# An expert layer on one core: the weighted rows of one table move from row-by-row gathering to a mix of dense blocks and gathered rows

## The chip, the cores and the metric

The kernel runs on one core of one Trainium2 chip. The metric is the device time of one execution in microseconds. The kernel before took 3014.68 us as the median of three runs (3013.31, 3014.68 and 3020.75).

## The reference

The reference runs three layers over 256 tokens of 2048 numbers each. The change touches only the last one, whose end is an expert layer: each token chooses, for each of 8 heads, 16 of 16,384 experts. An expert is one row of 2048 f32 numbers (8 KB) in a table u and one in a table v. The token's dot with the u row, put through a gelu and multiplied by the softmax weight of the choice, weighs the v row:

```python
def peer_ffn(h, wq, keys, u_tab, v_tab):
    ...
    e = (jnp.take_along_axis(i1, ci // PEER_TOPK, axis=-1) * N_KEYS
         + jnp.take_along_axis(i2, ci % PEER_TOPK, axis=-1))
    gate = jax.nn.softmax(sc, axis=-1)
    ...
        a = jnp.einsum('nd,nhkd->nhk', xb, jnp.take(u_tab, eb, axis=0))
        w = (gb * jax.nn.gelu(a.astype(jnp.float32))).astype(xb.dtype)
        return jnp.einsum('nhk,nhkd->nd', w, jnp.take(v_tab, eb, axis=0))
...
        x_lat = x_lat + m_lat[5] * peer_ffn(hf, peer_wq[l], peer_keys[l], peer_u[l], peer_v[l])
    return rmsnorm(x_lat, norm_final)
```

The number of an expert is 128 times the key chosen on one side plus the key chosen on the other. The first side so names one of 128 blocks of 128 rows of a table, and the second side the row in it. Together a token's 8 heads choose 128 rows, and 256 tokens make 32,768 choices.

## The kernel before

Five engines run their own programs, written out by hand, and meet at semaphores: TensorE (PE), VectorE (DVE), ScalarE (ACT), GpSimd (POOL, which issues the gathers) and SyncE (SP, which issues plain loads). Up to about 1720 us the kernel computes the first two layers, the mixers of the third and the choice of experts for the first 128 tokens. The dense products there split each f32 matrix into a high and a low part (ACT makes `hi`, DVE makes `raw_lo`) and sum three fp32r products of 512 columns (L491, L492, L493).

The expert stage then goes through the tokens one at a time:

- POOL gathers the token's 128 rows of u into `u_ring` (4 buffers, L2537) and those of v into `v_ring` (5 buffers, L2544). Each gather moves 128 rows of 8 KB, 1 MB. A u gather waits until DVE has read the token four before; a v gather waits until PE has multiplied the token five before.
- PE copies the token's own 2048 numbers to all 128 partitions: `row_half` makes two bf16 products of 512 columns for each half of the row, from three bf16 parts of it (L2564), into banks 0 to 3 of PSUM.
- DVE multiplies the gathered u rows by the copied row and sums along it, 1024 columns at a time (L2655). One number for each expert stands in a column at the end. A half of a row is spread anew only when DVE has read the same half of the token before.
- ACT applies gelu (L2621) and multiplies by the softmax weight (L2623) into `column`, a stationary operand that is zero but for one column.
- PE multiplies the gathered v rows by this column in four f32 products of 512 columns (`pair_of` and `product`, L2570). Each is two passes in the trace, and each writes the full 128 rows of a bank in banks 4 to 7; the column's place sets which row of the bank the token's sum goes to.

While the first 128 tokens are worked on, DVE also chooses the experts of the other 128 (`choose_later_dve`), between dots. After token 127 the four banks are copied away (`mixture`) and the second 128 tokens go through them; the final norm of the first 128 is done beside them. The last norm (L2694 to L2720) for the second half of the tokens and the store of it stand at the end.

## Time and profile before

| | us |
|---|---|
| median of three runs | 3014.68 |
| the profiled execution | 3012.53 |
| its span in the trace | 3010.6 |
| first dot starts | 1726.20 |
| last dot ends | 2992.3 |

The span is the time between the first and the last instruction of the profiled execution; 1.9 us of its own time lie outside. Over the span PE is busy 93% of the time, DVE 66%, ACT 37% and POOL 18%, and its mean granted clock is 0.984 of full speed. The gathers of the expert stage are the work of one queue, filled by POOL; every transfer runs on the same 16 DMA engines.

### The profile page before, as it was taken

The page shows a single profiled execution, that of the slowest core. Times are in us where ns is not written, and L with a number is a line of the kernel's source. Part 1 is how long each engine was busy: PE and PEld are TensorE (multiplying, and loading weights), DVE is VectorE, ACT ScalarE, POOL GpSimd, SP SyncE. Part 2 cuts the span into 40 slices and gives each one's busy share as a digit, 9 for nine tenths or more (in the row PEclk, how much of TensorE's full clock was granted, in tenths as well). Part 3 has the DMA queues.
Part 4 walks back from the last instruction along what each step waited for, and adds up shares of the span by engine and source line. Part 5 has one row for each costly group of instructions (what it writes and reads, how often), then busy time and mean ns, then how long its engine had stood idle before and what let it go on. Part 6 is the DMA issues. An engine that isn't in the chain of part 4 may idle for free.

```text
span 3010.6 us, 31121 instructions
## 1 busy us (share of the span) xinstructions
PE 2805.4 (93%) x10726; PEld 1815.1 (60%) x10726; DVE 1986.8 (66%) x3602; ACT 1113.5 (37%) x2312; POOL 553.1 (18%) x629
## 2 busy tenths in 40 slices
PE   8999999999999999998889699999998989999997
PEld 6888887888887788876678433333333333333333
DVE  7788778888788867775866855555644554444445
ACT  5556555555556666444446311111111111111111
POOL 1000000000000000000000133333433443333332
PEclk9999999999999999997999899999999999999999
DMA  8666777777677866891364699999999999999997
GB/s 265 216 217 216 216 239 254 256 248 241 218 266 267 279 198 214 283 371 40 106 211 142 192 427 427 427 427 427 427 427 427 427 427 427 427 427 427 427 427 307
DMA packets 231664, 925.09 MB, mean 307 GB/s; under 512 B 19122, under 2 KB 19714, under 8 KB 152658
## 3 DMA queue, kind: packets, MB, share of 16 engines
q0 software_dynamic: 88208, 638.99, 51.5%
q1 hardware_dynamic: 139042, 270.57, 28.2%
q10 hardware_dynamic: 4258, 13.55, 1.4%
q8 instruction: 85, 1.39, 0.2%
q14 instruction: 71, 0.58, 0.1%
HBM read 916.75 MB, written 6.29 MB: 307 GB/s over the span
## 4 chain that ended last, share of the span: by engine, by line
PE 44%; DMA 39%; DVE 11%; ACT 2%; issue 2%; DVEq 1%; ACTq 0%; POOL 0%; POOLq 0%
DMA u_ring<-in_peer_u,idx 35%; PE bank L491 13%; PE bank L493 13%; PE bank L492 13%; DVE u_ring L2655 5%; DMA v_ring<-in_peer_v,idx 2%; DVE raw_lo L481 2%; DMA raw<-in_w_in 1%; DVE acc L564 1%; PE bank L876 1%; ACT hi L475 1%; PE bank L860 0%; PE bank L1505 0%; DMA raw<-in_w_out 0%; PE bank L2570 0%
## 5 line engine op out<-in xcount | busy, mean ns | idle before, releaser
L2570 PE MATMUL bank<-v_ring,column 128*128 128x512 f32 x2048 | 983.9, 603 | 105.5 <-DMA v_ring<-in_peer_v,idx 105.5
L2655 DVE CUSTOM_DVE_ANT_0 u_ring<-u_ring,bank 128x1024 f32<-128x1024 f32 x512 | 605.2, 1219 | 615.7 <-DMA u_ring<-in_peer_u,idx 615.2
L481 DVE TENSOR_TENSOR raw_lo<-raw,hi 128x512 fp32r<-128x512 f32 x1008 | 660.2, 692 | 230.0 <-ACT hi L475 224.5
L475 ACT ACTIVATE hi<-raw 128x512 fp32r<-128x512 f32 x1008 | 601.5, 628 | 434.4 <-PE bank L493 255.4
L2570 PEld LDWEIGHTS bank<-v_ring,column 128*128 128x128 f32 x2048 | 368.1, 189 | 509.1 <-issue 447.3
L491 PE MATMUL bank<-hi,xt_hi 128*128 128x512 f32 x1632 | 655.8, 402 | 19.5 <-DVE raw_lo L481 19.2
L492 PE MATMUL bank<-raw_lo,xt_hi 128*128 128x512 f32 x1632 | 638.5, 391 | 0.0
L493 PE MATMUL bank<-hi,xt_lo 128*128 128x512 f32 x1632 | 638.5, 391 | 0.0
L2621 ACT ACTIVATE act_out<-act_in,act_half 128x1 f32<-128x1 f32 x256 | 75.3, 294 | 1072.2 <-DVE act_half L2655 1063.6
L2537 POOL DMA_INDIRECT u_ring<-in_peer_u,idx x256 | 246.8, 964 | 719.2 <-DVE act_half L2655 680.2
L491 PEld LDWEIGHTS bank<-hi,xt_hi 128*128 128x128 f32 x1632 | 308.2, 189 | 92.5 <-DVE raw_lo L481 20.8
L493 PEld LDWEIGHTS bank<-hi,xt_lo 128*128 128x128 f32 x1632 | 307.7, 189 | 65.5
L492 PEld LDWEIGHTS bank<-raw_lo,xt_hi 128*128 128x128 f32 x1632 | 308.3, 189 | 59.9
L505 POOL DMA_DIRECT2D ada_ring<-in_ada_w x86 | 45.6, 531 | 1352.5 <-DVE acc L564 1146.7
L564 DVE SCALAR_TENSOR_TENSOR acc<-ada_ring,c_col,acc 128x2048 f32<-128x2048 f32 x112 | 263.4, 2352 | 17.6 <-DMA ada_ring<-in_ada_w 7.4
L2544 POOL DMA_INDIRECT v_ring<-in_peer_v,idx x256 | 241.5, 943 | 80.5 <-issue 77.8
L2564 PE MATMUL bank<-rows_kept,one_row 96*128 96x512 bf16 x768 | 229.8, 380 | 1.8 <-DVE act_in L2655 1.0
L2564 PEld LDWEIGHTS bank<-rows_kept,one_row 96*128 96x128 bf16 x768 | 75.0, 98 | 222.3 <-issue 154.8
L491 PE MATMUL bank<-hi,h_r 128*128 128x512 f32 x256 | 103.0, 402 | 3.3 <-DVE x L782 3.3
L493 PE MATMUL bank<-hi,h_r 128*128 128x512 f32 x256 | 100.1, 391 | 0.0
L492 PE MATMUL bank<-raw_lo,h_r 128*128 128x512 f32 x256 | 99.9, 390 | 0.0
L2564 PE MATMUL bank<-row_ring,one_row 96*128 96x512 bf16 x256 | 78.5, 389 | 5.8 <-DVE act_in L2655 5.7
(449 smaller groups left out, 2004.3 us busy)
## 6 DMA issues: line engine op xcount, KB each, us to landing
ada_ring<-in_ada_w POOLq DMA_DIRECT2D x86, 1024.0 KB, 6.5
raw<-in_w_in_ab SPq DMA_DIRECT2D x128, 512.0 KB, 3.8
raw<-in_w_in_c SPq DMA_DIRECT2D x128, 512.0 KB, 4.1
raw<-in_w_in SPq DMA_DIRECT2D x120, 512.0 KB, 4.0
raw<-in_w_out_ab SPq DMA_DIRECT2D x32, 512.0 KB, 4.1
raw<-in_w_out_c SPq DMA_DIRECT2D x32, 512.0 KB, 4.4
raw<-in_w_out SPq DMA_DIRECT2D x32, 512.0 KB, 4.5
raw<-in_peer_wq SPq DMA_DIRECT2D x32, 512.0 KB, 3.7
```

Source lines behind the costliest of these rows:

```text
L475: act.activation(hi[:, c % HI, :], raw[d % RAW][:, c % KC, :], ACT.Copy).then_inc(hi_ready, 1)
L481: dve.tensor_tensor(raw_lo[d % RAW][:, c % KC, :], raw[d % RAW][:, c % KC, :], hi[:, c % HI, :].bitcast(F32), ALU.subtract).then_inc(lo_sp ...
L491: pe.matmul(o, a_hi, b_hi, start=kk == 0, stop=False, skip_group_check=True)
L492: pe.matmul(o, a_hi, b_lo, start=False, stop=False, skip_group_check=True)
L493: last = pe.matmul(o, a_lo, b_hi, start=False, stop=kk == K - 1, skip_group_check=True)
L564: done = dve.scalar_tensor_tensor(o, ada_tile(i), c_col[:, v, k:k + 1], so_far, ALU.mult, ALU.add)
L2537: pool.indirect_dma_start(u_ring[:, n % RING, :], None, A["peer_u_2"][0], bass.IndirectOffsetOnAxis(ap=idx[:, n:n + 1], axis=0)).then_inc( ...
L2544: pool.indirect_dma_start(v_ring[m % VRING][:, :], None, A["peer_v_2"][0], bass.IndirectOffsetOnAxis(ap=idx[:, m:m + 1], axis=0)).then_inc ...
L2564: last = pe.matmul(bank[:, 2 * hf + b, :], wide(one_row[0:3 * BATCH, i:i + 1], [3 * BATCH, P]), rows[:, c:c + 512], start=True, stop=True)
L2570: return pe.matmul(bank[:, 4 + c, :], column[:, m % ZRING, P - 1 - m % P:2 * P - 1 - m % P], v_ring[m % VRING][:, c * N:(c + 1) * N], star ...
L2621: act.activation(act_out[:, j:j + 1], act_in[:, j:j + 1], ACT.Gelu_apprx_tanh, bias=act_half[:, j:j + 1])
L2655: dve.tensor_tensor_reduce(u, u, bank[:, 2 * hf:2 * hf + 2, :].rearrange("p b n -> p (b n)"), 1.0, 0.0, ALU.mult, ALU.add, (act_in, act_ha ...
```

## The change

The u rows of all 256 tokens are gathered first, and all dots are made before any v row is multiplied. The v table is then treated in two ways:

- **Dense blocks.** Blocks 72 to 127 of the table (56 of 128) are loaded whole, 1 MB each, by SP into two buffers (`v_raw`). ACT and DVE split each into a high and a low part, and PE multiplies it by a matrix of weights with a column for each token: 3 fp32r products for each of 4 column chunks and each of 2 halves of the tokens, 24 a block and 1344 in all. The weights of all choices in those blocks are laid out during the dots: for each token ACT makes two one-hot matrices from the chosen keys (`mark`, four operations and a drain), weighs one of them (`weigh`), PE multiplies one by the other into a 128x56 matrix of the token (`place`), and ACT takes four tokens' matrices at a time to `placed_w` (`take`).
- **Gathered rows.** The rows of the other 72 blocks are still gathered token by token, into 8 buffers. From the ninth gather on, `bounds_check` leaves out the rows whose number is in a dense block, and their weight in `column` is zero. Four tokens are multiplied together (`four`): 16 f32 products with a stationary operand of 32 columns, which write to four different quarters of the partitions of a bank. `column_of` fixes which tokens share a four. The 64 fours stand between the first 54 blocks, mostly one behind each, and ten times two.

The order of both is written out, as `VALUES` and `fours_after`. The last two blocks go chunk by chunk, and the final norm of all 256 tokens stands at the end. The new kernel's lines are numbered anew, so the same step has another line there.

On POOL, before, the first gathers of the expert stage stand so (`column` is the stationary operand, cleared first):

```order
L2530 MEMSET column_222 128x1536
L2537 DMA u_ring_227<-in_peer_u_2,idx_216 128x2048 x2
L2544 DMA v_ring0_228<-in_peer_v_2,idx_216 128x2048
L2537 DMA u_ring_227<-in_peer_u_2,idx_216 128x2048
L2544 DMA v_ring1_229<-in_peer_v_2,idx_216 128x2048
L2537 DMA u_ring_227<-in_peer_u_2,idx_216 128x2048
L2544 DMA v_ring2_230<-in_peer_v_2,idx_216 128x2048
```

and in the changed kernel:

```order
L2576 MEMSET column_234 128x512
L2583 DMA u_ring_238<-in_peer_u_2,idx_216 128x2048 x256
L2568 DMA v_ring0_239<-in_peer_v_2,idx_216 128x2048
L2568 DMA v_ring1_240<-in_peer_v_2,idx_216 128x2048
L2568 DMA v_ring2_241<-in_peer_v_2,idx_216 128x2048
L2568 DMA v_ring3_242<-in_peer_v_2,idx_216 128x2048
L2568 DMA v_ring4_243<-in_peer_v_2,idx_216 128x2048
L2568 DMA v_ring5_244<-in_peer_v_2,idx_216 128x2048
L2568 DMA v_ring6_245<-in_peer_v_2,idx_216 128x2048
L2568 DMA v_ring7_246<-in_peer_v_2,idx_216 128x2048
L2573 COPY column_234<-w_gathered_235 128x1 x9
```

All 256 u gathers now stand ahead of the first v gather; behind them eight v gathers follow each other, and from then on the copy of a token's weights into `column` stands ahead of each.

On PE, before, a stretch near the end of the expert stage, with a copied row (L2564) and the product with v rows (L2570) by turns, reads:

```order
L2570 MATMUL bank<-v_ring4_232,column_222 128x512 x2
L2564 MATMUL bank<-rows_kept_224,one_row_218 128x512 x2
L2570 MATMUL bank<-v_ring0_228,column_222 128x512 x2
L2564 MATMUL bank<-rows_kept_224,one_row_218 128x512 x2
L2570 MATMUL bank<-v_ring0_228,column_222 128x512 x2
L2564 MATMUL bank<-rows_kept_224,one_row_218 128x512 x2
```

In the changed kernel no product with v rows stands among the copied rows any more. Behind the last of them, the end of a dense block (L2674, L2675, L2676) and the beginning of a four (L2662) reads:

```order
L2674 MATMUL bank<-w_hi_249,vw_hi_251 128x512
L2675 MATMUL bank<-w_lo_250,vw_hi_251 128x512
L2676 MATMUL bank<-w_hi_249,vw_lo_252 128x512
L2662 MATMUL bank<-v_ring0_239,column_234 32x512
L2662 MATMUL bank<-v_ring1_240,column_234 32x512
L2662 MATMUL bank<-v_ring2_241,column_234 32x512
L2662 MATMUL bank<-v_ring3_242,column_234 32x512
```

The full-width products with single tokens are gone. Products of 32 columns for four tokens, from four buffers, follow each other on the four quarters of one bank, and dense products stand around them.

The core of the diff:

```diff
...
-RING, VRING, ZRING = 4, 5, 6
+RING, VRING = 4, 8
+DENSE = 56
+FIRST_DENSE = NK - DENSE
...
+        def column_of(n):
+            return n // P * P + n % 4 * 32 + n % P // 4
+        def fours_after(b):
+            last = S // 4 if b >= DENSE - 2 else (b + 1) * (S // 4) // (DENSE - 2)
+            return range(b * (S // 4) // (DENSE - 2), last) if b < DENSE - 2 else []
...
+        VALUES = [(b, c) for b in range(DENSE - 2) for c in range(4)] + [(b, c) for c in range(4) for b in (DENSE - 2, DENSE - 1)]
...
+            def gather_v(m, bound):
+                i = column_of(m)
+                pool.indirect_dma_start(v_ring[m % VRING][:, :], None, A["peer_v_2"][0], bass.IndirectOffsetOnAxis(ap=idx[:, i:i + 1], axis=0),
+                                        **bound).then_inc(v_landed[m % VRING], 16)
+            def weigh(m):
+                i = column_of(m)
+                pool.tensor_copy(column[:, m % VRING, 31:32], w_gathered[:, i:i + 1]).then_inc(weight_made, 1)
...
-                for m in ([n - 1] if n else []) + ([n] if n == S - 1 else []):
-                    if m == 2:
-                        pool.wait_ge(gate_multiplied, 1)
-                    if m >= VRING:
-                        pool.wait_ge(pair_multiplied, read(m - VRING))
-                    pool.indirect_dma_start(v_ring[m % VRING][:, :], None, A["peer_v_2"][0],
-                                            bass.IndirectOffsetOnAxis(ap=idx[:, m:m + 1], axis=0)).then_inc(v_landed[m % VRING], 16)
...
+            pool.wait_ge(idx_ready, 2)
+            for m in range(VRING):
+                if m == 4:
+                    pool.wait_ge(half_spread, 2 * S)
+                gather_v(m, {})
+            pool.wait_ge(w_masked, 1)
+            pool.drain()
+            for m in range(VRING):
+                weigh(m)
+            for m in range(VRING, S):
+                pool.wait_ge(four_multiplied, (m - VRING) // 4 + 1)
+                weigh(m)
+                gather_v(m, dict(bounds_check=FIRST_DENSE * NK - 1, oob_is_err=False))
...
+        def values_sp(sp):
+            table = A["peer_v_2"][0].rearrange("(b p) d -> b p d", p=P)
+            for b in range(DENSE):
+                if b < 2:
+                    sp.wait_ge(halves_read, 2 * (S - 3 + b))
+                else:
+                    sp.wait_ge(lo_split, CHUNKS + 4 * (b - 1))
+                if b == 1:
+                    sp.wait_ge(halves_read, 2 * (S - 2))
+                sp.dma_start(v_raw[b % 2][:, :], table[FIRST_DENSE + b]).then_inc(w_landed[b % 2], 16)
...
+            def place(n):
+                if n % 4 == 0 and n >= 8:
+                    pe.wait_ge(weights_taken, n // 4 - 1)
+                pe.wait_ge(one_hot, n + 1)
+                pe.matmul(bank[:, 4 + n // 4 % 2, (n % 4) * DENSE:(n % 4 + 1) * DENSE], hot_side1[:, n % 4, :], hot_side0[:, n % 4, :],
+                          start=True, stop=True).then_inc(placed, 1)
...
-            for n in range(S - 2):
-                row_half(n + 2, 0)
-                pair_of(n, 0)
...
+                row(n + 2)
+                place(n)
...
+            def four(f):
+                for m in range(4 * f, 4 * f + 4):
+                    pe.wait_ge(v_landed[m % VRING], 16 * (m // VRING + 1))
+                pe.wait_ge(weight_made, 4 * f + 4)
+                for c in range(4):
+                    for q in range(4):
+                        m = 4 * f + q
+                        i = m % P // 4
+                        last = pe.matmul(bank[32 * q:32 * q + 32, 4 * (m // P) + c, :], column[:, m % VRING, 31 - i:63 - i], v_ring[m % VRING][:, c * N:(c + 1) * N],
+                                         start=False, stop=True, skip_group_check=True)
+                last.then_inc(four_multiplied, 1)
...
+            for s, (b, c) in enumerate(VALUES):
+                pe.wait_ge(vw_low, b + 1)
+                pe.wait_ge(lo_split, CHUNKS + s + 1)
+                for t in range(T):
+                    o = bank[:, 4 * t + c, :]
+                    a_hi, a_lo = vw_hi[:, b % 2, t * P:(t + 1) * P], vw_lo[:, b % 2, t * P:(t + 1) * P]
+                    pe.matmul(o, a_hi, w_hi[:, s % 4, :], start=b == 0, stop=False, skip_group_check=True)
+                    pe.matmul(o, a_hi, w_lo[:, s % 4, :], start=False, stop=False, skip_group_check=True)
+                    last = pe.matmul(o, a_lo, w_hi[:, s % 4, :], start=False, stop=True, skip_group_check=True)
+                last.then_inc(chunk_multiplied, 1)
+                if c == 3:
+                    for f in fours_after(b):
+                        four(f)
...
+            def take(g):
+                act.wait_ge(placed, 4 * g + 4)
+                t = 4 * g // P
+                act.activation(placed_w[t][:, :, 4 * g - t * P:4 * g - t * P + 4], bank[:, 4 + g % 2, 0:4 * DENSE].rearrange("p (j c) -> p c j", j=4),
+                               ACT.Copy).then_inc(weights_taken, 1)
+            def mark(n):
+                at_ = slice(n, n + 1)
+                if n >= 4:
+                    act.wait_ge(placed, n - 3)
+                act.activation(apart1[:, n % 2, :], count128[:, :], ACT.Abs, scale=-1.0, bias=side_t[1][:, at_])
+                act.activation(apart0[:, n % 2, :], count128[:, FIRST_DENSE:], ACT.Abs, scale=-1.0, bias=side_t[0][:, at_])
+                act.drain()
+                act.activation(hot_side1[:, n % 4, :], apart1[:, n % 2, :], ACT.Relu, scale=neg_gate_t[:, at_], bias=gate_t[:, at_])
+                act.activation(hot_side0[:, n % 4, :], apart0[:, n % 2, :], ACT.Relu, scale=-1.0, bias=1.0)
...
+                act.activation(act_all[:, n:n + 1], act_in[:, j:j + 1], ACT.Gelu_apprx_tanh, bias=act_half[:, j:j + 1])
...
-                act.activation(column[:, n % ZRING, P - 1:P], act_out[:, j:j + 1], ACT.Copy, scale=gate_t[:, n:n + 1]).then_inc(weight_made, 1)
+                act.activation(hot_side0[:, n % 4, :], hot_side0[:, n % 4, :], ACT.Copy, scale=act_all[:, n:n + 1]).then_inc(one_hot, 1)
...
+            def weights(b):
+                if b >= 2:
+                    act.wait_ge(chunk_multiplied, PRE + CHUNKS + 4 * b - 4)
+                for t in range(T):
+                    last = act.activation(vw_hi[:, b % 2, t * P:(t + 1) * P], placed_w[t][:, b, :], ACT.Copy)
+                last.then_inc(vw_high, 1)
...
+                act.wait_ge(w_landed[b % 2], 16 * (LOADS[b % 2] + b // 2 + 1))
+                if s >= 4:
+                    act.wait_ge(chunk_multiplied, PRE + CHUNKS + s - 3)
+                act.activation(w_hi[:, s % 4, :], v_raw[b % 2][:, c * N:(c + 1) * N], ACT.Copy).then_inc(hi_ready, 1)
...
+            dve.wait_ge(one_hot, S)
+            dve.scalar_tensor_tensor(w_gathered[:, :], side_t[0][:, :], float(FIRST_DENSE), act_all[:, :], ALU.is_lt, ALU.mult)
+            dve.drain()
+            dve.tensor_tensor(w_gathered[:, :], w_gathered[:, :], gate_t[:, :], ALU.mult).then_inc(w_masked, 1)
...
+                dve.wait_ge(hi_ready, PRE + CHUNKS + s + 1)
+                dve.tensor_tensor(w_lo[:, s % 4, :], v_raw[b % 2][:, c * N:(c + 1) * N], w_hi[:, s % 4, :].bitcast(F32), ALU.subtract).then_inc(lo_split, 1)
...
+        def add_dve(dve, c):
+            cols = slice(c * N, (c + 1) * N)
+            dve.wait_ge(chunk_multiplied, PRE + CHUNKS + chunk_done(c))
+            if c == 0:
+                dve.wait_ge(four_multiplied, S // 4)
+            for t in range(T):
+                dve.tensor_tensor(xe[t][:, cols], bank[:, 4 * t + c, :], m_row[1][:, cols], ALU.mult)
+            dve.drain()
+            for t in range(T):
+                dve.tensor_tensor(x[:, t, cols], x[:, t, cols], xe[t][:, cols], ALU.add).then_inc(last_added, 1)
...
```

## Rows read from the trace of the kernel before

**Rows 1.** Page, 40 slices of 75 us: GB/s moved

```profile
...
GB/s 265 216 217 216 216 239 254 256 248 241 218 266 267 279 198 214 283 371 40 106 211 142 192 427 427 427 427 427 427 427 427 427 427 427 427 427 427 427 427 307
...
```

**Rows 2.** Busy time by stretch of the expert stage, in us (instructions)

```profile
core 0: us, PE busy (x) PEld busy (x) DVE busy (x) ACT busy (x) POOL busy (x), PEclk, DMA share, GB/s
1700.00:1750.00 50.00, 28.16 (x66) 10.22 (x65) 32.16 (x97) 9.47 (x17) 16.02 (x17) 0.69 0.86 295
1726.00:2271.00 545.00, 498.82 (x1315) 200.17 (x1316) 295.41 (x613) 72.53 (x226) 211.13 (x223) 0.99 1.01 427
2271.00:2992.00 721.00, 659.60 (x1741) 264.93 (x1739) 351.17 (x590) 91.97 (x297) 272.46 (x285) 1.00 1.00 424
```

**Rows 3.** Waits, 1760 to 2960, DVE for DMA: us in total, times, longest

```profile
...
DVE u_ring L2655 <- DMA u_ring<-in_peer_u,idx: 581.0, 238, 4.7
...
```

**Rows 4.** Timeline at the stage's start: start, us, engine, line, operation [idle before]

```profile
...
1718.79 0.31 ACT L2478 ACTIVATE gate_f<-gate_f 128x128 f32<-128x128 f32 x1 [10.61 <-DVEq L2424]
...
1726.20 1.22 DVE L2655 CUSTOM_DVE_ANT_0 u_ring<-u_ring,bank 128x1024 f32<-128x1024 f32 x1 [5.22 <-DMA u_ring<-in_peer_u,idx]
...
1728.92 1.22 DVE L2655 CUSTOM_DVE_ANT_0 u_ring<-u_ring,bank 128x1024 f32<-128x1024 f32 x1
...
1730.06 1.22 DVE L2655 CUSTOM_DVE_ANT_0 u_ring<-u_ring,bank 128x1024 f32<-128x1024 f32 x1
...
1730.20 1.04 PE L2564 MATMUL bank<-row_ring,one_row 96*128 96x512 bf16 x2 [0.54 <-DVE act_in L2655]
...
```

**Rows 5.** The dots (L2655) alone on DVE, 1726 to 2271

```profile
1726.00:2271.00 545.00, 263.22 (x444) 0.99 1.01 427
```

**Rows 6.** Page, costliest groups: busy us, mean ns of one, idle before

```profile
...
L2570 PE MATMUL bank<-v_ring,column 128*128 128x512 f32 x2048 | 983.9, 603 | 105.5 <-DMA v_ring<-in_peer_v,idx 105.5
...
```

**Rows 7.** Timeline of one token at full clock

```profile
...
2199.94 1.88 PE L2570 MATMUL bank<-v_ring,column 128*128 128x512 f32 x4
...
2202.49 0.29 ACT L2621 ACTIVATE act_out<-act_in,act_half 128x1 f32<-128x1 f32 x1 [4.20 <-DVE act_half L2655]
...
2202.66 0.94 POOL L2537 DMA_INDIRECT u_ring<-in_peer_u,idx  x1 [2.68 <-DVE act_half L2655]
...
2202.85 0.29 ACT L2623 ACTIVATE column<-act_out,gate_t 128x1 f32<-128x1 f32 x1
...
2204.37 0.60 PE L2564 MATMUL bank<-rows_kept,one_row 96*128 96x512 bf16 x2
...
```

**Rows 8.** Timeline of a dense stretch before: first and ninth fp32r product, and the copies

```profile
...
1099.83 0.39 PE L491 MATMUL bank<-hi,xt_hi 128*128 128x512 f32 x1
...
1100.71 0.63 ACT L475 ACTIVATE hi<-raw 128x512 fp32r<-128x512 f32 x1 [0.67 <-PE bank L493]
...
1101.38 0.69 DVE L481 TENSOR_TENSOR raw_lo<-raw,hi 128x512 fp32r<-128x512 f32 x1 [0.61 <-ACT hi L475]
...
1101.65 0.39 PE L493 MATMUL bank<-hi,xt_lo 128*128 128x512 f32 x1
...
```

**Rows 9.** Timelines from 464.2 to 464.500, to 464.526 and to 464.560, line L1058

```profile
...
464.47 0.13 PEld L1058 LDWEIGHTS bank<-folded,fold 128*32 128x32 f32 x4 [0.17 <-issue]
...
464.47 0.22 PE L1058 MATMUL bank<-folded,fold 128*32 128x16 f32 x4
...
464.47 0.16 PEld L1058 LDWEIGHTS bank<-folded,fold 128*32 128x32 f32 x8 [0.17 <-issue]
...
464.47 0.26 PE L1058 MATMUL bank<-folded,fold 128*32 128x16 f32 x8
...
```

**Rows 10.** Timeline of the end

```profile
...
2992.24 0.08 DVE L2655 DVE_READ_ACCUMULATOR2_ANT act_half<- 128x1 f32 x1
...
2996.09 0.69 DVE L2706 TENSOR_TENSOR xe<-bank,m_row 128x512 f32<-128x512 f32 x1 [3.77 <-PE bank L2570]
...
3003.60 0.16 DVE L2713 TENSOR_REDUCE small<-small 128x1 f32<-128x4 f32 x1
...
3006.23 1.56 SPq L2817 DMA_DIRECT2D out<-x  x3
...
```

241 lines of the change are left out of this document (118 added, 123 removed).

## Prediction

> **What bounds the kernel now.** I read the slices of the page first. From 1726 us to nearly the end DMA moves 427 GB/s in every slice [rows 1], with TensorE at full clock [rows 2]. The waits say who is late: DVE stands 581 of these 1200 us waiting for gathered u rows [rows 3]. A token needs 128 rows of u and 128 of v at 8 KB, 2.097 MB, and at 427 GB/s that is 4.91 us. The stage's 1266 us are 256 such tokens and a little. So the expert stage ends when its 537 MB have been moved. PE comes next: 498.82 us busy of 545 [rows 2], and no more than a tenth is to be won while it does the same work.
>
> **The bytes.** I worked out the reference's choice of experts for its own inputs: 19,037 of the 32,768 chosen rows lie in blocks 0 to 71. With the eight gathers that bring all their rows 19,467 rows of v are gathered, 159.5 MB, and 56 blocks bring 58.7 MB. So 218.2 MB of v are moved in place of 268.4. The saving is 50 MB, 118 us at 427 GB/s. But u and v are no longer moved at the same time, so each half now has its own limit, and I sum by halves.
>
> **First half: u and dots.** DMA needs 2.456 us for a token (1.049 MB at 427 GB/s). DVE's two dots start 1.14 us apart [rows 4], 2.28 a token. A half of the copied row is written, handed over and read before it is written again: at full clock 0.60 [rows 7] + 0.14 (a dot ends at 1730.06, the copy starts at 1730.20) + 1.22 = 1.96, at low clock, as in the first copies, 1.04 + 0.14 + 1.22 = 2.40 [rows 4]. The clock of the copies in the new kernel can't be read here (0.69 in the rows of 1700 to 1750 [rows 2], full later), so I take the slower 2.40. That hides under 2.456, and so costs nothing where DMA is late.
>
> In the first 111 tokens (to 2271, where that number ended before) DVE also chooses the experts of the second half: 295.41 - 263.22 = 32.2 us in 169 instructions [rows 2, 5], with 0.07 us of drain between one and the next (ScalarE's gap from 2202.78 to 2202.85 [rows 7]) 44 us. Before this lay in DVE's idle time; now there is none: 111 x 2.40 + 44 = 310 us, above DMA's 273. The other 145 tokens go at DMA's pace, 356 us. With 3 us for the first block loads among the last gathers the last dot ends at 1726.2 + 310 + 356 + 3 = 2395. From below: DVE at 2.28 without drains, 285, gives 2367.
>
> ScalarE's work for a token grows from two operations to six, two drains and a quarter of a copy. Its 128x128 operation took 0.31 [rows 4], 128x1 with a pointer 0.29 [rows 7]: 6 x 0.30 + 2 x 0.07 + 0.08, about 2.0 us. That is hidden below 2.40. The 128x56 and 128x128 forms with a pointer for scale or bias are not in the trace; they lie between these rows and 0.63 for a 128x512 copy [rows 8]. I take the near end; the far one is a rival. The placing product on PE is two short passes in the time that v's four left free.
>
> **Second half: PE.** After the last dot 4 us go by until the first dense product (weights, a take, a split). A dense product comes every (1101.65 - 1099.83) / 8 = 0.2275 us [rows 8], so 1344 take 305.8 us. ScalarE's four copies a block and two small ones (3.1 us) and DVE's four subtractions (3.4 us) lie beside the block's 5.46 us; without that cover PE would wait by the difference, none here.
>
> A four is 16 f32 products of two passes. A full-width pass costs (1.88 - 0.60) / 3 = 0.427 us: four passes in 1.88 us, the last of them as long as one pass takes by itself, 0.603 [rows 6, 7]. What four quarters cost side by side must come from the one place that does the like, with 16 moving columns: L1058, four products into the four quarters of a bank, each with moving data of its own [rows 9]. By 464.500 four loads and four passes have begun, by 464.526 the other four loads, by 464.560 the other four passes. So all four quarters begin their first pass before the first begins its second, though the products are issued one after the other. I read it as four groups going side by side: a chunk costs 2 x 0.427, a four 8 x 0.427 = 3.41, and 0.25 for the change of form (the wait ahead of L1058's loads is 0.17; once and twice that are the ends). 64 x 3.66 = 234 us. Serially it would be 64 x 16 x 0.854 = 874 us.
>
> The Trainium skill speaks against this reading: "TensorE: Matmul & The Clock Gate", Part 3 (Packing small matmuls), says that matmuls start and end strictly in program order, so that the second pass of a quarter would hold up the first of the next. Rows 9 show the first passes of later quarters ahead of it; by the rule a four would cost 7.1 us, by the rows 3.66. It is the first rival below.
>
> **Second half: the gathers.** 218.2 MB at 427 GB/s are 511 us, PE's work 540. That would be hidden if the 16 DMA engines had equal shares. They have not, since rows are left out at random. For a four 18.6 rows per engine remain on the mean; of three ways of dealing 128 partitions to 16 engines the busiest has 21.4, 23.0 or 24.6 rows, averaged over two neighbouring fours as the ring of 8 buffers allows. A row costs an engine 4.91 / 16 = 0.307 us. With 23.0 and 7 rows of the dense block a period (56 blocks for 64 fours, 8 rows each, is 7) the busiest engine needs 9.20 us. PE needs 3.66 + 0.875 x 5.46 = 8.44. The difference, 0.76 x 64, is 49 us of waiting in front of the fours. The ends are 0 (PE at 8.44 hides 20.5 rows, so equal shares) and 80 (24.6 rows). POOL's four copies and gathers, 4 x (0.3 + 0.94 + 0.3) = 6.2 us [rows 7], fit into the period.
>
> The Trainium skill, "DMA: Bandwidth & Descriptors", The descriptor swizzle, gives each engine two runs of four partitions; by that deal the busiest has 23.0 rows, an estimate that agrees with the middle I took, and no run here shows the deal.
>
> **Tail.** From 3003.60 to the end of the span 7.0 us, before it 2.3 for the last chunk [rows 10], and about 4 for the other 128 tokens, whose norm lay beside dots and now is here: 13.3.
>
> **The sum.** 2395 + 4 + 305.8 + 234 + 49 + 13.3 = 3001 of span, against 3010.6. With 1.9 outside it is 3003 against the profiled execution's 3012.5; the median of the runs lies 2.2 above that, so 3006. The 118 us saved on DMA are given back: 37 in the first half, which takes 666 us where DMA would need 629, and 82 in the second, 593 for 511. The 9 us that are left are a rest of such sums. A measurement of this kernel can tell some 0.3%, 9 us, from no change: this forecast is no change, at its edge.
>
> **The rivals.**
> - *The quarters overlap only by two.* Each quarter's second pass holds the next quarter's first, or four streams of 512 columns share what 16 columns did not strain: 0.427 us a product, 437 us in place of 218. PE's period becomes 11.9 us, the 49 us of waiting vanish: 3006 + 219 - 49 = 3176, slower. For: rows 9 show only 16 columns. Against: the order of the starts in them. It decides as soon as a four costs more than about 4.7 us (4.42 is hidden by the busiest engine, and 18 us in 64 fours are past the limit of no change).
> - *Serial after all*: 874 for 218, 3006 + 656 - 49 = 3613. Against: L1058's eight passes begin within 0.09 us, below the time of one 512-column pass.
> - *ScalarE sets the pace of the dots.* At 2.8 us a token (0.42 for each of the forms not seen) 256 x 2.8 = 717 in place of 666: 3057; at 2.9, 3082.
> - *Rows left out still cost a transfer*: 268 + 59 MB, 766 us after the dots, 3180. That would be the change not doing what it says.
> - *The gathers are always there*, through a better spread than the busiest engine tells: no wait, 3006 - 49 = 2957, faster.
>
> **Chances.** Four groups side by side, rows left out free, dots at 2.4: 0.77, with a range of its own from 2957 (no wait) to 3060 (80 for 49 of waiting, 25 for slower dots). The faster rival is the lower part of it, 0.15 of the 0.77. ScalarE 0.07, overlap by two 0.10, left-out rows 0.04, serial 0.02. Within the main case half lies below 3006, a fourth within 0.3% of 3014.7, a fourth above: faster 0.38, same 0.18; slower 0.21 + 0.23 = 0.44. A range from 2955 to 3110 leaves out 0.16 above and little below.
>
> **What will show it.** The last dot at 2395, DVE in the first 111 tokens without waits and afterwards waiting for DMA; ScalarE at 2.0 us a token. Dense products 0.2275 us apart; a four in 3.4 to 3.7 us, its 32 passes in two rounds of four a chunk. In front of fours, waits for gathered rows of 0.8 us on the mean, with DMA below 427 GB/s on average. Wrong it would be by fours of 7 us, by dots at over 2.6 us, or by DMA time that does not fall with the rows left out.

## The result, and the profile after

The changed kernel took 3105.07 us as the median of four runs (3096.73 to 3108.24), the kernel before, beside it, 3016.83 (3013.31 to 3020.75). The ratio is 1.0279, with a 95% interval from 1.0262 to 1.0297: slower by 2.8%. The forecast was 3006, no change at its edge. The profiled execution took 3108.24 us, 104 us of span more than the sum of the prediction (3105.3 against 3001).

The page of the changed kernel, its span, the clock and the bytes in 40 slices of 78 us, and the group of the fours (busy us, mean ns, idle before it):

```profile
...
span 3105.3 us, 37558 instructions
...
PEclk9999999999999999987999555555555799999999
...
GB/s 263 212 215 230 217 227 261 237 257 242 240 254 257 282 172 245 344 203 7 241 134 171 314 402 400 363 379 418 416 406 404 323 343 333 319 322 336 339 314 233
...
L2662 PE MATMUL bank<-v_ring,column 128*32 128x512 f32 x2048 | 254.8, 641 | 100.1 <-DMA v_ring<-in_peer_v,idx 75.7
...
```

Against [rows 1] the line of bytes has two parts now. From the 24th slice the dots run with 363 to 418 GB/s, below the 427 of before, and with the clock at 0.5, which is the 1.2 GHz level. From the 32nd slice on the gathers of v run with 314 to 343 GB/s only. The group L2662 answers to L2570 in [rows 6]: 984 us of PE's passes have become 255, but PE stands 100 us idle ahead of them.

The two halves as stretches, in the columns of [rows 2]:

```profile
core 0: us, PE busy (x) PEld busy (x) DVE busy (x) ACT busy (x) POOL busy (x), PEclk, DMA share, GB/s
2090.00:2370.00 280.00, 259.34 (x659) 102.78 (x659) 259.84 (x441) 203.00 (x686) 102.12 (x110) 0.50 1.00 411
2470.00:2950.00 480.00, 417.47 (x2510) 231.71 (x2508) 129.81 (x246) 119.27 (x245) 230.88 (x381) 0.96 0.90 332
```

The second half is the surprising one. PE is busy 417 of 480 us, DMA moves 332 GB/s where 427 could be moved, and both wait for something. The view of waits, from the first dense product to the end, says for whom PE waits (total, times, longest):

```profile
...
PE bank L2662 <- DMA v_ring<-in_peer_v,idx: 75.7, 35, 6.8
...
POOL column L2573 <- issue: 27.8, 1, 27.8
...
PE bank L2662 <- POOL column L2573: 24.3, 2, 19.4
...
```

Where before DVE waited for gathered rows 238 times [rows 3], it is now PE, 35 times. Another wait is new: POOL's copies (L2573) stand 27.8 us once, with nothing named as their releaser, and that is passed on to PE for 19.4 us. It is at the start of the second half. The timeline there, in the columns of [rows 4]:

```profile
...
2413.61 1.05 POOL L2568 DMA_INDIRECT v_ring<-in_peer_v,idx  x1 [0.30 <-issue]
...
2416.00 0.77 PE L2674 MATMUL bank<-w_hi,vw_hi 128*128 128x512 f32 x1 [2.37 <-DVE w_lo L2784]
...
2442.43 1.01 POOL L2573 COPY column<-w_gathered 128x1 f32<-128x1 f32 x8 [27.76 <-issue]
...
2443.11 5.86 PE L2662 MATMUL bank<-v_ring,column 128*32 128x512 f32 x32 [19.36 <-POOL column L2573]
...
```

The last of the first eight gathers is issued at 2413.61. The next thing that POOL has to do is its drain (L2591) and the copies of weights, and these begin at 2442.43. By the events of landing the last of the eight gathers landed at 2440.48, so the drain ended only when they had all landed. Dense block 0 is done by 2424, and the first four starts with the copies. It takes 5.86 us.

One turn of the loop in the steady state (PE's loads and passes, POOL's copies and gathers):

```profile
...
2532.41 0.16 PEld L2662 LDWEIGHTS bank<-v_ring,column 128*32 128x32 f32 x8 [0.35 <-issue]
...
2532.87 0.13 PEld L2662 LDWEIGHTS bank<-v_ring,column 128*32 128x32 f32 x4 [0.30 <-issue]
...
2533.30 0.13 PEld L2662 LDWEIGHTS bank<-v_ring,column 128*32 128x32 f32 x4 [0.30 <-issue]
...
2532.41 3.64 PE L2662 MATMUL bank<-v_ring,column 128*32 128x512 f32 x32
...
2536.15 0.18 POOL L2573 COPY column<-w_gathered 128x1 f32<-128x1 f32 x1 [3.39 <-PE bank L2662]
...
2541.00 1.02 POOL L2568 DMA_INDIRECT v_ring<-in_peer_v,idx  x1 [0.15 <-issue]
...
2542.28 3.64 PE L2662 MATMUL bank<-v_ring,column 128*32 128x512 f32 x32 [0.56 <-DMA v_ring<-in_peer_v,idx]
...
2552.07 3.64 PE L2662 MATMUL bank<-v_ring,column 128*32 128x512 f32 x32 [0.46 <-DMA v_ring<-in_peer_v,idx]
...
2561.88 6.20 PE L2662 MATMUL bank<-v_ring,column 128*32 128x512 f32 x32 [6.17 <-DMA v_ring<-in_peer_v,idx]
...
```

Two things are to be seen. First, a four takes 3.64 us, and its loads come in rounds of four, 0.46 and 0.43 us apart: four quarters go side by side, as [rows 9] were read. Second, how buffers come round. The four of 2532.41 ends at 2536.05 and gives its four buffers free. POOL starts at 2536.15 and issues the last of their four gathers at 2541.00. PE takes these buffers up at 2552.07, after a wait of 0.46 for them. From one use to the next of the same buffers 19.66 us go by, for two fours: 9.83 us each, where PE has work for 8.4.

The end, with the last product, the first step of the norm and its last write:

```profile
...
3088.11 0.39 PE L2676 MATMUL bank<-w_hi,vw_lo 128*128 128x512 f32 x1
...
3095.47 0.16 DVE L2821 TENSOR_REDUCE small<-small 128x2 f32<-128x8 f32 x1 [0.82 <-ACTq L2805]
...
3097.40 3.81 DVE L2829 SCALAR_TENSOR_TENSOR x<-x,small,last_w 128x1024 f32<-128x1024 f32 x4
...
```

The last product ends at 3088.5 and the span at 3105.3: 16.8 us.

Where the 104 us are, against the sum: the first dot starts 10.3 later (1736.5 for 1726.2; the code ahead of it is the same, and over the profiles of this study it starts anywhere from 1720.1 to 1736.5). The dots take 675.7 for 669 (+6.7). From the last dot to the last product it is 676.4 for 593 (+83.6). The tail takes 16.8 for 13.3 (+3.5). So it is the second half that has to be explained.

### The profile page after: what moved, and what is told of

Read it like the earlier page. It is cut to its first block, busy times and chain, and to the rows that moved or that the text cites. A ratio compares the mean times of both kernels' runs of the same rounds, so it can differ in the third digit from the quotient of the medians.

```text
span 3105.3 us, 37558 instructions
## 1 busy us (share of the span) xinstructions
PE 2831.2 (91%) x12586; PEld 1918.7 (62%) x12586; DVE 2156.8 (69%) x3948; ACT 1595.3 (51%) x3738; POOL 616.4 (20%) x885
## 4 chain that ended last, share of the span: by engine, by line
PE 44%; DVE 16%; issue 13%; DMA 13%; POOL 9%; ACT 2%; DVEq 1%; POOLq 1%; ACTq 0%
PE bank L508 13%; PE bank L510 13%; PE bank L509 12%; DMA u_ring<-in_peer_u,idx 10%; DVE u_ring L2752 10%; POOL v_ring L2568 7%; POOL column L2573 2%; DVE raw_lo L498 1%; POOLq L2591 1%; DMA raw<-in_w_in 1%; PE bank L893 1%; DVE acc L581 1%; ACT hi L492 1%; PE bank L877 0%; PE bank L1522 0%
## 5 line engine op out<-in xcount | busy, mean ns | idle before, releaser
L2784 DVE TENSOR_TENSOR w_lo<-v_raw,w_hi 128x512 fp32r<-128x512 f32 x224 | 154.4, 692 | 488.1 <-ACT w_hi L2743 488.0
L2629 PE MATMUL bank<-rows_kept,one_row 96*128 96x512 bf16 x768 | 397.5, 621 | 50.8 <-DVE act_in L2752 28.9
L2743 ACT ACTIVATE w_hi<-v_raw 128x512 fp32r<-128x512 f32 x224 | 140.9, 631 | 503.1 <-PE bank L2676 503.1
L2662 PE MATMUL bank<-v_ring,column 128*32 128x512 f32 x2048 | 254.8, 641 | 100.1 <-DMA v_ring<-in_peer_v,idx 75.7
L2568 POOL DMA_INDIRECT v_ring<-in_peer_v,idx x256 | 260.5, 1018 | 70.1 <-issue 67.2
L2637 PEld LDWEIGHTS bank<-hot_side,hot_side 128*128 128x128 f32 x512 | 172.0, 337 | 95.8 <-issue 69.6
L2662 PEld LDWEIGHTS bank<-v_ring,column 128*32 128x32 f32 x2048 | 70.4, 117 | 255.9 <-issue 255.9
L2629 PEld LDWEIGHTS bank<-rows_kept,one_row 96*128 96x128 bf16 x768 | 51.3, 112 | 254.6 <-DVE act_half L2752 193.2
L2674 PE MATMUL bank<-w_hi,vw_hi 128*128 128x512 f32 x448 | 181.7, 406 | 2.4 <-DVE w_lo L2784 2.4
L2675 PE MATMUL bank<-w_lo,vw_hi 128*128 128x512 f32 x448 | 175.7, 392 | 0.0
```

The costliest lines, as they stand in the source:

```text
L2568: pool.indirect_dma_start(v_ring[m % VRING][:, :], None, A["peer_v_2"][0], bass.IndirectOffsetOnAxis(ap=idx[:, i:i + 1], axis=0), **bound) ...
L2629: last = pe.matmul(bank[:, 2 * hf + b, :], wide(one_row[0:3 * BATCH, i:i + 1], [3 * BATCH, P]), rows[:, c:c + 512], start=True, stop=True)
L2662: last = pe.matmul(bank[32 * q:32 * q + 32, 4 * (m // P) + c, :], column[:, m % VRING, 31 - i:63 - i], v_ring[m % VRING][:, c * N:(c + 1) ...
L2674: pe.matmul(o, a_hi, w_hi[:, s % 4, :], start=b == 0, stop=False, skip_group_check=True)
```

## The experiments

Three theories stood at the start. *Drain*: POOL's drain holds up the first copies of weights. *Pairs*: ten times two fours follow each other, and the second has no time to be filled. *Engines*: the 16 DMA engines set the period, by unequal shares (the prediction's) and by left-out rows that still cost a transfer. After the first four runs came *loop*: a ring of two fours can't be refilled in the time of two periods, however they are spread. The number that tells them apart is the period T, the time between the starts of two fours. It is read from the row of the line: last start less first start, less 3.05 us within the last four (3.64 - 0.59), by 63. In the changed kernel:

```profile
L2662 PE MATMUL bank<-v_ring,column x2048: 589/592/1063, 2443.1 to 3076.8; 128*32 128x512 f32 x187
```

T = (3076.8 - 2443.1 - 3.05) / 63 = 10.0 us. The other kernels' T are worked out in the same way.

### The drain ahead of the gathers

```diff
             pool.memset(column[:, :, :], 0.0)
+            pool.drain()
...
             pool.wait_ge(w_masked, 1)
-            pool.drain()
             for m in range(VRING):
                 weigh(m)
```

> POOL's drain ahead of the first copies of weights stands right behind the memset of column instead, ahead of the u gathers; nothing else changes. Theory 'drain': in the changed kernel the drain holds POOL until the eight gathers before it have landed (the last at 2440.5, the first copy at 2442.4), and TensorE stands 19.4 us ahead of the first four. Without it the first four starts when gathers 0 to 3 have landed, some 10 us behind the last dot instead of 31, and 14 to 22 us are gained. Rival 'engines': the DMA engines are the limit of the whole second half, so what is won at its start is lost later in waits for gathered rows: 0 to 5 us gained.

Measured: 3091.4 us (3090.43 to 3102.97), ratio 1.0265 (1.0233 to 1.0297). The timeline at the same place:

```profile
...
2405.59 1.09 POOL L2568 DMA_INDIRECT v_ring<-in_peer_v,idx  x1 [0.30 <-issue]
...
2406.68 3.23 POOL L2573 COPY column<-w_gathered 128x1 f32<-128x1 f32 x8
...
2417.37 3.64 PE L2662 MATMUL bank<-v_ring,column 128*32 128x512 f32 x32 [1.02 <-DMA v_ring<-in_peer_v,idx]
...
2433.79 5.49 PE L2662 MATMUL bank<-v_ring,column 128*32 128x512 f32 x32 [7.11 <-DMA v_ring<-in_peer_v,idx]
...
```

The copies now start at 2406.68, as the last gather's issue ends (2405.59 + 1.09), and PE waits 1.0 us ahead of the first four instead of 19.4. The median is 13.7 us lower, though the ranges of the two kernels overlap; the same move with the fours spread evenly (the two kernels that follow) gave 9.9. Part of the 19.4 comes back: the second four waits 7.1 us for gathers 4 to 7. That the drain had waited for the gathers to land is shown by this, and it was worth some 10 to 14 of the 88 us lost. T is 10.1.

### The fours spread evenly

```diff
-        def fours_after(b):
+        def fours_after(s):
...
+            spots = 4 * (DENSE - 2)
+            return range(s * (S // 4) // spots, (s + 1) * (S // 4) // spots) if s < spots else []
...
-                if c == 3:
-                    for f in fours_after(b):
-                        four(f)
+                for f in fours_after(s):
+                    four(f)
```

The fours stand every 3.375 chunks, none behind another.

> The 64 fours are put behind every third or fourth chunk of 512 columns (216 chunks of the first 54 blocks), evenly, instead of behind whole blocks with ten pairs. Theory 'pairs': the second four of a pair waits 3.6 to 7.0 us, 56 us in ten, because its gathers were issued only one block and one four earlier, and fours behind such a wait run at low clock (4.5 to 5.9 us from first to last pass instead of 3.05, some 20 us). Evenly spaced, 45 to 75 us are gained. Rival 'engines': left-out rows cost an engine about 0.08 us each and the shares are unequal, so the engines need the 10.0 us between fours that were measured; the waits spread over all fours and the gain is under 15 us.

Measured: 3104.57 (3098.21 to 3112.89), ratio 1.0296 (1.0262 to 1.0329), and T as before:

```profile
L2662 PE MATMUL bank<-v_ring,column x2048: 589/592/1062, 2433.5 to 3076.5; 128*32 128x512 f32 x187
```

T = (3076.5 - 2433.5 - 3.05) / 63 = 10.2. But for the 17.8 us ahead of the first four, no wait was longer than 4.4 us, and yet PE stood idle ahead of the fours for 100.3 us in all, against 100.1. Pairs are not the cause.

### Both

The two edits together.

> The moved drain and the evenly spaced fours together. Theories 'drain' and 'pairs' both right: 60 to 95 us below the changed kernel, 3010 to 3045. Rival 'engines': under 20 us below it, since only DMA time counts.

Measured: 3094.69 (3085.46 to 3096.41), ratio 1.0265 (1.024 to 1.029), T 10.0. This kernel is the base of the later ones, but for three that are edits of the changed kernel itself.

```profile
L2662 PE MATMUL bank<-v_ring,column x2048: 589/592/1063, 2420.7 to 3055.3; 128*32 128x512 f32 x187
```

### All rows left out

```diff
-                gather_v(m, dict(bounds_check=FIRST_DENSE * NK - 1, oob_is_err=False))
+                gather_v(m, dict(bounds_check=0, oob_is_err=False))
```

An edit of the changed kernel itself: from the ninth gather on no row but number 0 is brought.

> The bound of the gathers from the ninth on is 0, so that nearly all of their rows are left out (their rows are missing from the sum). Theory 'engines': a left-out row is still a packet of about 0.08 us; 248 gathers give some 31,700 such packets, about 165 us of all 16 engines or 0.28 of their time, with 1 MB blocks beside them; no four waits for rows any more except the second of a pair, and 60 to 90 us are gained. If left-out rows cost nothing, the gathers' queue shows hardly any share of the engines. Theory 'pairs': the second four of a pair still waits 1 to 4 us for POOL's 5.5 us of issuing and the landing.

Measured: 2995.23 us (one run), T 8.4. The first four still waits 18.3 us for the drain; ahead of the others there are no waits, also not where two follow each other. The stretch, and the gather queue's packets (packets, MB, share of 16 engines) with the landing of a gather:

```profile
2470.00:2950.00 480.00, 480.00 (x3007) 271.13 (x3010) 154.51 (x291) 142.83 (x293) 289.88 (x463) 1.00 0.35 108
```

```profile
...
q0 software_dynamic: 33363, 0.17, 3.2%
...
v_ring<-in_peer_v,idx POOLq DMA_INDIRECT x232, 2.1
...
```

33,363 packets, nearly all of left-out rows, took 3.2% of 16 engines' 480 us: 0.032 x 480 x 16 / 33363 = 0.0074 us each. The 0.08 us that I had expected for one are refuted by a factor of ten; left-out rows are nearly free, and so no part of the cause. The issuing by POOL, done 6.0 us after the end of the four before, was still there, and alone it holds nothing up. For comparison the same rows of the changed kernel, which has about as many packets for a gather (27,649 for 191, where here it is 33,363 for 232):

```profile
...
q0 software_dynamic: 27649, 116.37, 67.8%
...
v_ring<-in_peer_v,idx POOLq DMA_INDIRECT x191, 7.7
...
```

### No row left out

```diff
-                gather_v(m, dict(bounds_check=FIRST_DENSE * NK - 1, oob_is_err=False))
+                gather_v(m, {})
```

> The changed kernel without the bound: all 128 rows of every gather are brought, those of dense blocks with weight zero, so the computation is the same. Every engine then has equal shares, 128 x 8 KB for a gather: 4.19 + 0.92 MB a period, 12.0 us at 427 GB/s. Theory 'loop': landing takes longer with more rows, 2 T = 3.66 + 6 + 14 to 17, T is 12 to 13.3, and the run 125 to 210 us above the changed kernel. Rival 'left-out rows cost as much as rows': the same time as the changed kernel.

This, too, is an edit of the changed kernel itself. Measured: 3244.01 (one run), 139 us more than the changed kernel, T 12.1:

```profile
2470.00:2950.00 480.00, 368.26 (x2068) 196.12 (x2061) 104.69 (x198) 96.49 (x198) 188.12 (x314) 0.89 1.00 417
```

Here the 16 engines are the limit (417 GB/s, with a busy share of 1.00). It shows what a limit by transfers looks like. The changed kernel, with 332, doesn't look like it.

### The dots without the placing product

```diff
-                pe.matmul(bank[:, 4 + n // 4 % 2, (n % 4) * DENSE:(n % 4 + 1) * DENSE], hot_side1[:, n % 4, :], hot_side0[:, n % 4, :],
-                          start=True, stop=True).then_inc(placed, 1)
+                pe.sem_inc(placed, 1)
```

An edit of the changed kernel itself: the tokens' weight matrices are not made. It asks whether TensorE, at 1.2 GHz and busy 259 of 280 us, holds up the dots.

> The changed kernel without the 256 products that place the weights of the dense blocks (what is taken from the bank is then not a weight). In the changed kernel 145 tokens of the dots' second part took 2.60 us each, where DMA alone needs 2.456; TensorE at low clock copies a row in 2.18 us and places in 0.3 to 0.5 more. Theory 'TensorE': without the placing product a token takes 2.46 to 2.50 and the dots end 12 to 20 us sooner. Rival 'DMA': the gathers set the 2.60, nothing is gained.

Measured: 3099.14 (one run). The dots took 671.7 us for 675.7, with PE busy 283.7 for 320.8 us of the stretch from 2050 to 2400, and DMA at 411 for 407 GB/s. I had expected 12 to 20 us if it were TensorE; so it is not the placing product. Whether TensorE's copies are the limit this run can't tell; the run with eight buffers for u does.

### Four gathers ahead of their copies

```diff
             for m in range(VRING, S):
                 pool.wait_ge(four_multiplied, (m - VRING) // 4 + 1)
-                weigh(m)
                 gather_v(m, dict(bounds_check=FIRST_DENSE * NK - 1, oob_is_err=False))
+                if m % 4 == 3:
+                    for k in range(m - 3, m + 1):
+                        weigh(k)
```

> On top of moved drain and even fours: POOL issues the four gathers of a four first and copies their weights after them, so the last gather of a four is issued some 0.8 us earlier. Theory 'loop': the ring holds two fours, so a four's buffers must be refilled within two periods less a four; issuing takes 6 us and the last landing 10 us more (both measured in the changed kernel), 2 T = 3.66 + 16, T = 9.85 (10.0 measured). 0.8 us off the issue is 0.4 us off each of 62 periods, about 25 us below e3_both. Rival 'engines': the DMA engine with most rows sets T by its throughput, and the time of issue does not matter: within 8 us of e3_both.

Measured: 3089.91 (3077.99 to 3090.1), ratio 1.0232 (1.0203 to 1.0261), T 10.1. The issue of the last of four gathers begins 4.78 us after the end of the four that freed its buffer, in place of 5.02, and it lands 10.54 after this beginning in place of 10.28 (means, from the events of landing). What the issue gained the landing lost, and the 4.8 us of the median are within the spread of the two. The expected 25 us were missed: the copies cost less of the loop than I thought (0.24 us, not 0.8), and taken alone this run came out as *engines* had it, within 8 us. So it doesn't decide between the two; the next one does.

### A ring of twelve

```diff
-RING, VRING = 4, 8
+RING, VRING = 4, 12
...
-        placed_w = [at(f"placed_w{t}", [P, DENSE, P], o) for t, o in ((0, H_AT), (1, XT_AT))]
+        placed_w = [at("placed_w0", [P, DENSE, P], H_AT)] * 2
```

Both halves of the tokens share one matrix of weights, and the last norm's row isn't loaded, which makes the space; the sums are so not the reference's, and the work is the same but for that load.

> On top of moved drain and even fours: 12 buffers for gathered rows instead of 8, three fours (room is made by one placed_w for both token halves and by leaving out the load of the last norm's weights, so the sums are not the reference's; the work is the same). Theory 'loop': 3 T = 3.66 + 16 is no limit any more, T falls from 10.0 to TensorE's 8.4 to 8.7 and the run is 75 to 100 us below e3_both. Rival 'engines': the busiest engine needs 9.0 to 9.7 us a four averaged over three of them, the waits stay at 0.5 to 1.3 us a four, and at most 60 us are gained.

Measured: 2991.44 (2986.94 to 2996.34), ratio 0.9923 (0.9898 to 0.9948), 103 us less than with eight buffers. The stretch, and the line of the fours:

```profile
2470.00:2950.00 480.00, 474.95 (x2959) 262.88 (x2952) 150.77 (x287) 139.11 (x286) 270.12 (x443) 1.00 0.99 391
```

```profile
L2663 PE MATMUL bank<-v_ring,column x2048: 589/592/1061, 2413.5 to 2957.2; 128*32 128x512 f32 x187
```

T = (2957.2 - 2413.5 - 3.05) / 63 = 8.6, 0.15 above PE's own work (3.64 + 0.875 x 5.46 = 8.42). The same rows by the same engines come at 391 GB/s, with the clock at 1.00. *Engines* had allowed 9.0 at best, with the shares averaged over three fours instead of two. So neither throughput nor shares held the changed kernel: the number of buffers did. This is the run that decides for *loop*. The 63 periods are 91 of the 103 us.

### Equal and unequal shares

Both kernels are the base with half of the rows of each gather. In the first the half is the partitions 0 to 31 and 64 to 95 of each gather (with the row numbers moved into the lower half of the table), in the second it is left to the numbers:

```diff
+            for p in (32, 96):
+                dve.memset(idx2[p:p + 32, :], 16383)
...
-                gather_v(m, dict(bounds_check=FIRST_DENSE * NK - 1, oob_is_err=False))
+                gather_v(m, dict(bounds_check=8191, oob_is_err=False))
```

```diff
-                gather_v(m, dict(bounds_check=FIRST_DENSE * NK - 1, oob_is_err=False))
+                gather_v(m, dict(bounds_check=7894, oob_is_err=False))
```

> On top of moved drain and even fours: from the ninth gather on exactly the rows of partitions 0 to 31 and 64 to 95 are brought and those of the other 64 left out (other rows than the reference's), so every gather brings 64 rows and, if an engine serves the same number of partitions of each stretch of 32, equal shares. To be set against the next run with the same number of rows dealt at random. Theory 'unequal shares': the last landing comes 1 to 2 us earlier than there, T is 8.4 to 8.6 and the run 35 to 55 us below it. Rival 'bytes alone': both runs have the same T within 0.15 us.

> On top of moved drain and even fours: the bound lies at row 7894, the middle of all chosen rows, so that half of the 32,768 rows are left out at random (rows between there and the dense blocks are missing from the sum). Fewer rows than e3_both (16 in place of 18.6 for an engine and four). Theory 'unequal shares': T 9.1 to 9.4, waits of about 0.8 us a four remain. Rival 'bytes alone': T falls as the bytes do, to 8.5.

Measured: 3027.03 and 3047.3 (one run each). Their lines of the fours:

```profile
L2663 PE MATMUL bank<-v_ring,column x2048: 589/592/1061, 2419.2 to 2996.8; 128*32 128x512 f32 x187
```

```profile
L2662 PE MATMUL bank<-v_ring,column x2048: 589/592/1061, 2408.9 to 3017.1; 128*32 128x512 f32 x187
```

T is 9.1 and 9.6, 0.49 apart, 31 us over 63 periods. From its first to its last event a gather's landing is spread over 2.25 us with the fixed half, 4.07 with the random one. The Trainium skill, "DMA: Bandwidth & Descriptors", The descriptor swizzle, deals these 64 partitions out four to each of the 16 engines; the smaller spread agrees. So unequal shares are real, but less than the 35 to 55 us expected here. The random half also differs in the number of rows from gather to gather, which these runs don't separate from the shares of the engines. The even half still has T at 9.1, far above 8.42: the loop again.

### Dense blocks not loaded

```diff
-                sp.dma_start(v_raw[b % 2][:, :], table[FIRST_DENSE + b]).then_inc(w_landed[b % 2], 16)
+                if b < 2:
+                    sp.dma_start(v_raw[b % 2][:, :], table[FIRST_DENSE + b]).then_inc(w_landed[b % 2], 16)
```

The base, with all 56 blocks using the first two loads.

> Moved drain and even fours, and only the first two dense blocks are loaded, whose values stand for all later blocks (so the sum is another): 54 MB less beside the gathers. Theory 'loop': the last landing of a four comes 2 to 3 us sooner without 1 MB blocks on the same engines, T falls to 8.5 to 9.0 and the run is 60 to 95 us below e3_both. Rival 'latency of the gather itself': the landing stays at 10 us and T at 9.8 or more.

Measured: 3006.07 (one run), T 8.8:

```profile
2470.00:2950.00 480.00, 462.10 (x2867) 259.04 (x2865) 146.67 (x277) 135.24 (x277) 268.69 (x439) 1.00 0.82 279
```

The last of four gathers has landed 7.92 us after the beginning of its issue in place of 10.28. So 2.4 us of the landing belong to the block loads beside them, and to shorten the loop by this much takes most of the waits away. Fewer bytes would have helped a limit by throughput as well, so for the choice between the two theories this run counts little.

### Ten buffers, the whole computation

```diff
-RING, VRING = 4, 8
+RING, VRING = 4, 10
...
-        v_ring = [at(f"v_ring{i}", [P, D], o) for i, o in enumerate([RAW_AT + 8192 * i for i in range(4)] + [H_AT + 28672 + 8192 * i for i in range(3)] + [row_ring_at])]
+        v_ring = [at(f"v_ring{i}", [P, D], o) for i, o in enumerate([RAW_AT + 8192 * i for i in range(4)] + [H_AT + 28672 + 8192 * i for i in range(3)] + [gate_t_at + 8192 * i for i in range(2)] + [H_AT + 53248])]
...
-        last_w = at("last_w", [P, D], H_AT + 53248)
+        last_w = v_ring[6]
```

The space comes from the gates, dead once the weights are masked, and from the last norm's row, which is loaded into a buffer of the ring that is free by then. It has both edits of the base.

> The whole computation: moved drain, even fours, and ten buffers for gathered rows. Two lie where the softmax weights, the keys and the first copied rows lay until the last weight is made (so their first gathers wait for it), one where the last norm's weights were loaded; these are loaded behind the last block into a buffer that is free by then. Theory 'loop': half of a four's gathers are now issued one period earlier, the last one 3 us instead of 6 after its buffer is free, so 2 T = 3.66 + 3 + 9 or less is below TensorE's 8.44; T 8.5 to 8.9, and the run is 70 to 100 us below e3_both, 2990 to 3025, level with or faster than before. Rival 'unequal shares and bytes alone': T stays above 9.3, 3050 or more.

Measured: 3015.57 over 12 runs (3005.66 to 3020.72), ratio 0.9991 (0.998 to 1.0002), 79 us less than the base. The two stretches of the view above, and the line of the fours:

```profile
2090.00:2370.00 280.00, 259.78 (x660) 103.17 (x660) 260.50 (x441) 203.70 (x687) 103.31 (x110) 0.50 1.00 412
2470.00:2950.00 480.00, 464.09 (x2866) 255.91 (x2854) 145.89 (x276) 134.61 (x276) 266.39 (x438) 0.99 0.97 379
```

```profile
L2664 PE MATMUL bank<-v_ring,column x2048: 592/592/1063, 2418.2 to 2982.8; 128*32 128x512 f32 x187
```

T is 8.9, and 379 GB/s come in the second half. The loss is gone, with two buffers more.

### Eight buffers for u

```diff
+        DEEP = range(P, S - 8)
+        def slot(n):
+            return (n - DEEP.start) % (2 * RING) if n in DEEP else n % RING
...
-                if n >= RING:
-                    pool.wait_ge(halves_read, read(n - RING))
+                if before(n) is not None:
+                    pool.wait_ge(halves_read, read(before(n)))
```

An edit of the kernel with ten buffers for v. For the tokens 128 to 247 the u rows go through eight buffers; the four more are later those of v.

> e12_ring10 (the whole computation), and eight buffers for u rows instead of four for tokens 128 to 247, the four added ones where the second half's choice lay. Theory 'loop', now for the dots: with four buffers a gather of u is issued behind the dot four tokens earlier, lands 7.5 us after its issue and is read in 2.4, so 4 T = 10.0 to 10.3 and T = 2.5 to 2.6, as measured. With eight T is DMA's 2.456 or TensorE's 2.47: 10 to 17 us are gained in 120 tokens, 2998 to 3006, faster than before by 0.3 to 0.6%. Rival 'TensorE at low clock' (2.47 plus handoffs sets the 2.60, which leaving out the placing product alone could not show): within 4 us of e12_ring10.

Measured: 3002.31 (2993.66 to 3007.37, six runs), ratio 0.9951 (0.9935 to 0.9967). This version beats both kernels, the one before by 0.5%, the changed one by 3.3% (3002.31 against 3105.07). Its two stretches:

```profile
2090.00:2370.00 280.00, 265.94 (x677) 105.57 (x677) 266.82 (x452) 208.57 (x704) 105.00 (x113) 0.50 1.01 427
2470.00:2950.00 480.00, 464.79 (x2867) 256.95 (x2860) 146.99 (x280) 135.36 (x278) 267.18 (x441) 0.99 0.97 381
```

The dots move 427 GB/s, DMA's full rate of before, where four buffers give 412; from the first dot of token 128 to that of token 255 it takes 317.6 us for 325.9. TensorE's copies at the same clock (0.50) keep up with that, so here, too, it was a loop, and these 8.3 us show it.

### 52 dense blocks

```diff
-DENSE = 56
+DENSE = 52
```

> e13_uring8 with 52 dense blocks instead of 56: 1,000 rows more are gathered, 4 MB less loaded in blocks, and TensorE's work for a four falls from 8.44 to 8.09 us. Theory 'unequal shares': T, 8.9 with ten buffers, is set partly by the engine with most rows, so it falls by 0.1 at most and the run is within 8 us of e13_uring8. Rival 'TensorE': T falls by the whole 0.35, 22 us.

Measured: 3010.43 over nine runs (3001.8 to 3021.03), ratio 0.998 (0.9965 to 0.9995), 8.1 us more than with 56 (it is the kernel with eight buffers for u, with fewer blocks). PE has 22 us less to do, but T is 9.0, and PE's waits for gathered rows grow from 23.1 to 50.6 us. Both expectations had T fall. That more gathered rows need a deeper ring fits this, but was not tried.

## Why the prediction was wrong, by its steps

**Right.** *The fours*: 3.64 us for the 3.66 summed. The rule of the Trainium skill ("TensorE: Matmul & The Clock Gate", Part 3, Packing small matmuls) that matmuls start and end strictly in program order makes it 7.1 only if it is read pass by pass, as the prediction read it. The trace shows the rounds of four instead, 0.43 us apart. Read of whole products the rule is not against the trace, where the last pass of the last product is also the last to end. *Left-out rows are free* (the rival that they cost a transfer): by the run with all rows left out, 0.007 us each. ScalarE was busy 203 of 280 us in the stretch shown above, so that rival fell. The pace of 0.2275 us a dense product and the 4 us after the last dot (3.9) held.

**Right in its sum, by luck.** *The dots*: 669 summed, 675.7 measured, at the low clock that was taken for the copies. But the first 111 tokens took 299.3 us for 310, and the other 145 took 376.4 for 359. These 145 did not go at DMA's pace: four buffers held them up, as the run with eight shows for 8 of the 17 us. The two misses nearly cancel. (The last sum is a little off as well: 3001 + 1.9 + 2.2 is 3005, not 3006.)

**The step that failed** is the one called *Second half: the gathers*, with the words "The difference, 0.76 x 64, is 49 us of waiting in front of the fours". It took the longest of PE's work, the busiest engine's rows and POOL's issue as the period, as if all three ran beside each other without end. With two fours in the ring they don't: for the same buffers they follow one another. From a four's start, by the means of the changed kernel: the four 4.0, until the last of its gathers is issued 5.0, until the last of them has landed 10.1, until a four that waits for it starts 0.25: 19.3 us for two periods, so 9.7 for one, against 10.0 measured and 9.20 summed. Over all fours, also those whose rows were there before their turn, the last step is 1.0, and the sum is the measured 20.0. This takes the period apart; the test of it is the ring of twelve. The prediction had the ring's depth in hand, but used it only to average the rows over two fours, and left the landing out. The rows it rests on do not show it, but the trace of the kernel before does (us from issue to landing, the median):

```profile
...
v_ring<-in_peer_v,idx POOLq DMA_INDIRECT x256, 18.2
...
```

These are whole gathers, with up to nine in flight, so the number can't be carried over. But a landing of twice the period summed was reason enough to add one up.

What the 10 us of landing consist of is shown in part: 2.4 are the block loads beside the gathers, and the unequal shares make 1.3 where half of the rows are brought (9.61 with the random half, 8.34 with the fixed one). The rest, the rows themselves and what lies in front of them, was not taken apart. The term of unequal shares seems mis-sized as well: 0.49 us a period between those halves, for 0.76 summed with somewhat more rows.

The 83.6 us of the second half then are:
- 19.4: POOL's drain waits for the first eight gathers. It was in the diff, and I gave it no price.
- 32: the other waits ahead of the fours, 100.1 - 19.4 = 80.7 for 49 summed. This is the loop.
- 33: the fours and what lies around them, 254.8 in passes and 11.8 for which no row names a wait (676.4 - 3.9 - 305.8 - 254.8 - 100.1), for 234 summed. The 21 in passes go with the clock. Ten fours, those behind the ten longest waits, took 5.1 to 6.5 us, and the others 3.64. Below stand the four of 2561.88, which followed a wait of 6.17, and the one of 2552.07, which followed 0.46 (in the columns of [rows 2]); their clocks are 0.50, the 1.2 GHz level, and 1.00. With all rows left out and no waits, T is 8.4, no more than 3.66 and the dense products. So this part goes when the waits go; the 11.8 were not taken apart.

```profile
...
2561.80:2567.00 5.20, 5.12 (x25) 1.38 (x29) 0.00 (x0) 0.00 (x0) 0.00 (x0) 0.50 0.84 325
2552.00:2555.80 3.80, 3.64 (x32) 1.13 (x32) 1.09 (x3) 0.73 (x3) 0.00 (x0) 1.00 0.95 354
...
```

**The rival that was too optimistic**, gathers always there, needed a spread better than the busiest engine tells; with twelve buffers (T 8.6) it is nearly so. The other side was priced for fours that cost too much, and not for buffers that come round too slowly. The range, 2955 to 3110, held the time by luck: 3105 lies 45 us above the upper end of the main case's own range (3060), and the part above that was there for dots paced by ScalarE (3057 to 3082), which didn't happen.

**Open.** The first dot's 10.3 us: it differs between profiles of kernels with the same code ahead of it, and nothing was tried on it.
